# Two heads per attention item and a respaced scan schedule in the mixed stage of a two-layer hybrid trunk

### What does this kernel compute?

```python
shift, scale, gate = split(silu(c) @ ada_w + ada_b, 3)          # per sample, [1024, 3072] weights
p = (rms_norm(x, norm_w) * (1 + scale) + shift) @ w_in
# A: S_t = diag(a_t) S_{t-1} + k_t^T v_t ; o_t = q_t S_t, forward and backward, 4 heads, dk 32, dv 64
# C: 4 query heads, 2 key/value heads, 64 wide: softmax over a band of 3 blocks of 128, 256 context keys, a sink
# D: 4 heads, 64 wide: softmax over 8 x 16 neighbours with a relative bias, and 256 context keys
y = concat(a * silu(a_g), b * silu(b_g), c * silu(c_g), d * silu(d_g)) @ w_out
x = x + gate * y
```

### What was edited?

Attention items hold two heads that sit on partitions 0 to 63 and 64 to 127. Their scores go, alternating, to two neighbouring banks, and one exponential, one mask and one normalisation handle both. The normalisation on VectorE writes an f32 tile, and GpSimd multiplies it by the gate into the output tile. Two score buffers of two banks each take the place of three of one bank, and the ring of exponentials has 7 tiles of two heads instead of 8 of one. In the scan, `z` of step t and `cum` of step t-1 become one unit on one bank, the later phases move one slot back, and a slot places attention chunks and masks between the scan phases. The mixed stage of each layer computes its own gate, in 4 blocks; the shift and scale of layer 1, 8 blocks, move to the output projection of layer 0.

```diff
-NMOD = 16
-RING = 6
+NMOD = 4
+RING = 5
+NPT = 7
...
-        self.ps = [nc.alloc_psum_tensor("psb%d" % i, [128, 512], F32).ap() for i in range(8)]
+        bank = nc.alloc_psum_tensor("psb", [128, 8, 512], F32).ap()
+        self.ps4, self.ps = bank[:, 0:4, :], [bank[:, i, :] for i in range(8)]
...
-        t.PT, t.dn = ar.ring([128, 512], BF16, 8), ar.ring([128, 8], F32, 4)
-        m.blk, m.row4 = ar.get([128, 8, 256], F32), ar.get([2, 256], F32)
+        t.PT, t.dn = ar.ring([128, 2, 512], BF16, NPT), ar.ring([128, 8], F32, 4)
+        t.nrm = ar.ring([128, 4, 64], F32, 2)
...
+        o.mblk, o.mrow = ar.ring([128, 8, 256], F32, 2), ar.get([2, 256], F32)
...
-            for h in range(4):
+            for hg in range(2):
...
+        def chunk(k):
+            nonlocal score
+            if cur and k < len(cur.banks):
+                if k == 0:
+                    cur.s0 = score
+                assert cur.s0 + k == score
+                put('score', cur, k)
+                score += 1
+                masked.append((cur, k))
+
+        def mask():
+            while masked:
+                x, k = masked.pop(0)
+                put('mask', x, k)
+
+        def phase(*todo):
+            for what, back in todo:
+                st = at(t - back)
+                if st is None or what in ('at', 'q4') and not st.full or what == 'os' and not st.first:
+                    continue
+                if what in ('fs', 'fe', 'fr', 'y') and not st.fin:
+                    continue
+                put(what, st)
         for t in range(slots):
+            cur = prev = None
+            if i <= m and t * (m + 1) >= i * slots:
+                if i in early:
+                    put('bias', early[i])
+                cur = items[i] if i < m else None
+                prev = items[i - 1] if i else None
+                i += 1
+            chunk(0)
+            phase(('os', 5), ('fs', 5), ('qk', 2))
+            chunk(1)
+            mask()
+            phase(('at', 3), ('fe', 6))
+            if prev:
+                put('value', prev)
+            chunk(2)
+            mask()
+            if t < n or 0 <= t - 1 < n:
+                put('zc', (at(t), at(t - 1)))
+            phase(('fr', 5), ('q4', 2))
+            chunk(3)
+            mask()
+            phase(('ok', 4), ('y', 6))
+            mask()
+            if t % 5 == 3 and t // 5 < 4:
+                put('mod', t // 5)
+                score += 1
+            if t % 5 == 0 and 1 <= t // 5 <= 4:
+                put('turn', t // 5 - 1)
+                score += 1
+                if t // 5 == 4:
+                    put('gate', 0)
...
-        if s >= 3:
-            e.wait_ge(self.s.t.ex.sem, self.s.t.ex.at(l, s - 2))
-        return self.ps[s % 3]
+        if s >= 2:
+            e.wait_ge(self.s.t.ex.sem, self.s.t.ex.at(l, s - 1))
+        return self.ps4[:, s % 2 * 2:s % 2 * 2 + 2, :]
...
-                for k, blocks in enumerate(it.banks):
-                    bank = self.score_free(e, l, it.s0 + k)
-                    for kt, col, lo, hi in blocks:
-                        mm = e.matmul(bank[:, col:col + (hi - lo) * 128],
+                bank = self.score_free(e, l, it.s0 + k)
+                for kt, col, lo, hi in it.banks[k]:
+                    for h in range(2):
+                        j = slice(h * 64, h * 64 + 64)
+                        mm = e.matmul(bank[:, h, col:col + (hi - lo) * 128],
                                       lhsT=T[pslot(kt // 2)][j, 2 + hg, kt % 2 * 128:kt % 2 * 128 + 128],
                                       rhs=T[pslot(it.p)][j, hg, lo * 128:hi * 128], start=True, stop=True)
-                    mm.then_inc(t.qk.sem, 1)
+                mm.then_inc(t.qk.sem, 1)
...
+                for h in range(2):
+                    V, hv = (v.CV, it.hg) if it.kind == 'c' else (v.DV, 2 * it.hg + h)
+                    for qi in range(2):
+                        bl = [(k, b) for k, blocks in enumerate(it.banks) for b in blocks if b[2] <= qi < b[3]]
+                        o0 = (h * 2 + qi) * 66
+                        for n, (k, (kt, col, lo, hi)) in enumerate(bl):
+                            c0 = col + (qi - lo) * 128
+                            mm = e.matmul(ps[4][:, o0:o0 + 65], lhsT=v.PT[(it.pt0 + k) % NPT][:, h, c0:c0 + 128],
+                                          rhs=V[pslot(kt // 2)][:, kt % 2, hv * 66:hv * 66 + 65],
+                                          start=(n == 0), stop=(n == len(bl) - 1))
                 mm.then_inc(t.pv.sem, 1)
...
+            elif u.what == 'zc':
+                st, pr = u.x
+                zg = ps[5]
+                if pr:
+                    if pr.before:
+                        e.wait_ge(g.ee.sem, g.ee.at(l, pr.n))
+                        if pr.before.f:
+                            e.wait_ge(g.kt.sem, g.kt.at(l, pr.before.f))
+                    self.a_ready(e, l, pr)
+                    e.wait_ge(g.lo.sem, g.lo.at(l, pr.n + 1))
+                if st:
+                    c, d = st.c, st.d
+                    e.matmul(zg[:, 0:128], lhsT=a.LRx[:, c * 128:(c + 1) * 128], rhs=a.Wx[:, d * 128:(d + 1) * 128],
+                             start=True, stop=False)
+                    e.matmul(zg[:, 0:128], lhsT=a.ones[0:1, :], rhs=a.bhl[0:1, 0, d * 128:(d + 1) * 128],
+                             start=False, stop=False)
+                    mm = e.matmul(zg[:, 0:128], lhsT=a.ones[0:1, :], rhs=a.bhl[0:1, 1, d * 128:(d + 1) * 128],
+                                  start=False, stop=True)
+                if pr:
+                    d, r = pr.d, pr.n % RING
+                    if pr.full:
+                        tr, A = zg.bitcast(BF16), self.a_tile(pr)
+                        e.transpose(out=tr[:, 768:896], in_=A[:, 0:128], identity=self.ident_b)
+                        e.transpose(out=tr[:, 896:1024], in_=A[:, 128:256], identity=self.ident_b)
+                    lo, hi = (0, 128) if pr.full else (127, 128) if d == 0 else (0, 1)
+                    for hl in range(2):
+                        e.matmul(zg[:, 128 + lo:128 + hi], lhsT=a.gH[r][:, hl, :], rhs=a.trib[:, d, lo:hi],
+                                 start=(hl == 0), stop=(hl == 1))
+                    for hl in range(2):
+                        mm = e.matmul(zg[:, 256:384], lhsT=a.trib[:, 2 + d, :], rhs=a.gH[r][:, hl, :],
+                                      start=(hl == 0), stop=(hl == 1))
+                mm.then_inc(g.zc.sem, 1)
...
+                i = (it.s0 + k) % 2 * 2
+                e.activation(out=v.PT[b % NPT][:, :, 0:w], in_=self.ps4[:, i:i + 2, 0:w], func=AF.Exp).then_inc(t.ex.sem, 1)
...
+            elif u.what == 'zc':
+                st, pr = u.x
+                zg = ps[5]
+                nzc += 1
+                e.wait_ge(g.zc.sem, g.zc.at(l, nzc))
+                if st:
+                    r = st.n % RING
+                    if st.ring:
+                        e.wait_ge(g.lo.sem, g.lo.at(l, st.ring.n + 1))
+                    e.activation(out=a.eT[st.n % 2], in_=zg[:, 0:128], func=AF.Exp, scale=-1.0).then_inc(c_.sem, c_.up())
+                    ready = c_.n
+                if pr:
+                    q = pr.n % RING
+                    if pr.ring:
+                        e.wait_ge(g.sb.sem, g.sb.at(l, pr.ring.n + 1))
+                    lo, hi = (0, 128) if pr.full else (127, 128) if pr.d == 0 else (0, 1)
+                    e.activation(out=a.Eq[q][:, lo:hi], in_=zg[:, 128 + lo:128 + hi], func=AF.Exp, scale=-1.0 / 16)
+                    if pr.full:
+                        e.activation(out=a.Ek[q], in_=zg[:, 128:256], func=AF.Exp, scale=1.0 / 16)
+                    e.activation(out=a.Eh[q], in_=zg[:, 256:384], func=AF.Exp, scale=-1.0 / 16).then_inc(g.ee.sem, 1)
+                if st:
+                    e.wait_ge(c_.sem, ready)
+                    e.activation(out=a.gS[r], in_=a.eT[st.n % 2], func=AF.Ln, bias=1.0).then_inc(c_.sem, c_.up())
+                    if st.ring:
+                        e.wait_ge(g.zc.sem, g.zc.at(l, st.ring.n + 2))
+                    e.wait_ge(c_.sem, c_.n)
+                    e.activation(out=a.gH[r][:, 0, :], in_=a.gS[r], func=AF.Copy).then_inc(g.hi.sem, 1)
...
-                    e.tensor_tensor(out=d[:, 0:2], in0=ov[:, :, 64], in1=bc(v.es[:, it.h:it.h + 1], [128, 2]),
+                    e.tensor_tensor(out=d[:, 0:4].rearrange("p (h q) -> p h q", q=2),
+                                    in0=ov[:, :, 64].rearrange("p (h q) -> p h q", q=2),
+                                    in1=bc(v.es[:, 2 * it.hg:2 * it.hg + 2].unsqueeze(2), [128, 2, 2]),
                                     op=ALU.add).then_inc(c_.sem, c_.up())
                     e.wait_ge(c_.sem, c_.n)
-                    e.reciprocal(out=d[:, 4:6], in_=d[:, 0:2]).then_inc(c_.sem, c_.up())
+                    e.reciprocal(out=d[:, 4:8], in_=d[:, 0:4]).then_inc(c_.sem, c_.up())
                 else:
```

(125 more changed lines are left out.)

150 lines of the change are left out of this document (57 added, 93 removed).

### Where does the old version spend its time?

One profiled execution on the slowest core, in us unless ns is written; L12 is line 12 of the kernel. 1 busy time (PEld: TensorE's weight loads), 2 busy tenths in 40 slices (PEclk: granted clock), 3 DMA queues, 4 the chain that ended last, 5 costly groups with the idle time before them and its releaser, 6 DMA issues.

```text
span 2419.8 us, 47309 instructions; the slowest of 8 cores (2384.9 to 2419.8 us)
## 1 busy us (share of the span) xinstructions
PE 1795.2 (74%) x12244; PEld 997.3 (41%) x12244; DVE 1300.7 (54%) x3754; ACT 1298.7 (54%) x2959; POOL 939.6 (39%) x1224
## 2 busy tenths in 40 slices
PE   4399989990688898888374883499967278875647
PEld 1254444540355454444342441255545145443523
DVE  0166766763466657767582221267775246575732
ACT  1476767752566665667451221577756556564511
POOL 1134443455355546667304111134452235575101
PEclk8699999995577766666577996699989555555569
DMA  8434433316433322330515877433333711213267
GB/s 284 140 86 93 122 102 94 103 59 187 129 115 102 96 84 77 113 104 23 167 40 190 264 260 250 143 94 99 97 113 114 199 48 52 60 40 84 73 195 240
DMA packets 181142, 298.51 MB, mean 123 GB/s; under 512 B 27330, under 2 KB 133316, under 8 KB 175444
## 3 DMA queue, kind: packets, MB, share of 16 engines
q1 hardware_dynamic: 160324, 222.68, 31.1%
q0 software_dynamic: 20560, 72.79, 9.4%
HBM read 209.54 MB, written 85.89 MB: 122 GB/s over the span
## 4 chain that ended last, share of the span: by engine, by line
PE 51%; DMA 16%; issue 8%; DVE 7%; ACT 7%; POOL 5%; SPq 4%; POOLq 1%; ACTq 0%; DVEq 0%
PE psb L604 18%; PE psb L1203 7%; PE psb L1799 5%; DMA work<-Ymix 5%; PE psb L1221 4%; DMA work<-wp 4%; PE psb L1289 3%; DMA work<-xin 3%; ACT work L1326 2%; PE psb L586 2%; POOL work L1538 2%; PE psb L1262 1%; DMA work<-X 1%; POOL work L1515 1%; ACT work L659 1%
## 5 line engine op out<-in xcount | busy, mean ns | idle before, releaser
L604 PE MATMUL psb<-work 128*128 128x512 bf16 (+2 forms) x2752 | 600.2, 378 | 15.8 <-ACT work L669 15.6
L604 PEld LDWEIGHTS psb<-work 128*128 128x128 bf16 x2752 | 272.2, 99 | 321.1 <-issue 34.7
L1326 ACT ACTIVATE work<-psb 128x512 bf16<-128x512 f32 (+2 forms) x668 | 308.3, 543 | 58.5 <-PE psb L1203 57.3
L1203 PE MATMUL psb<-work 64*128 64x256 bf16 (+1 forms) x1324 | 261.7, 346 | 98.0 <-DMA work<-Gs 73.0
L1203 PEld LDWEIGHTS psb<-work 64*128 64x128 bf16 x1324 | 133.5, 118 | 231.9 <-issue 192.2
L1402 DVE TENSOR_TENSOR work<-work 128x256 bf16<-128x256 bf16 (+2 forms) x288 | 127.9, 461 | 177.5 <-ACT work L1326 176.3
L1515 POOL TENSOR_TENSOR work<-work 128x512 bf16<-128x512 bf16 (+1 forms) x180 | 166.0, 941 | 101.1 <-ACT work L1326 100.5
L1799 PE MATMUL psb<-work 128*128 128x512 bf16 x800 | 191.7, 396 | 0.0
L1221 PE MATMUL psb<-work 128*128 128x65 bf16 x2300 | 145.5, 230 | 57.4 <-POOL work L1515 26.6
L875 POOL TENSOR_TENSOR work<-work 128x384 f32<-128x384 f32 x54 | 59.5, 1102 | 318.4 <-DVE work L798 318.4
L586 PE MATMUL psb<-keep,work 128*128 128x128 f32 x544 | 79.9, 294 | 135.6 <-ACT work L651 112.8
(11 more groups left out here) (170 smaller groups left out, 3585.6 us busy)
## 6 DMA issues: line engine op xcount, KB each, us to landing
work<-xin SPq DMA_DIRECT2D x68, 512.0 KB, 5.7
work<-X SPq DMA_DIRECT2D x50, 512.0 KB, 4.5
work<-wp SPq DMA_DIRECT2D x16, 1552.0 KB, 9.0
work<-ada_w SPq DMA_DIRECT2D x24, 1024.0 KB, 5.7
X<-work POOLq DMA_DIRECT2D x34, 512.0 KB, 6.7
work<-Aqkv SPq DMA_DIRECT2D x53, 256.0 KB, 3.0
work<-Ymix SPq DMA_DIRECT2D x50, 256.0 KB, 4.6
Gs<-work POOLq DMA_DIRECT2D x12, 1024.0 KB, 5.7
```

What stands on the lines that cost most here:

```text
L604: mm = e.matmul(ps[2 + m % 4][:, 0:hi - lo], lhsT=p.hT[i % 3][:, q, :], rhs=p.W[:, q, lo:hi], start=(q == 0), stop=(q == 7))
L1203: mm = e.matmul(bank[:, col:col + (hi - lo) * 128], lhsT=T[pslot(kt // 2)][j, 2 + hg, kt % 2 * 128:kt % 2 * 128 + 128], rhs=T[pslot(it.p)] ...
L1326: e.activation(out=v.PT[b % 8][:, 0:w], in_=ps[(it.s0 + k) % 3][:, 0:w], func=AF.Exp).then_inc(t.ex.sem, 1)
```

### How long did it take before?

| | us |
|---|---|
| median of 3 runs | 2444.84 |
| lowest, highest | 2426.5, 2485.06 |
| the profiled execution, its own time | 2421.3 |
| its span, slowest core | 2419.8 |
| spans of the 8 cores | 2384.9 to 2419.8 |

### Faster or slower?

New time over old: 1.035, so slower.

The changed kernel is slower: 2529.85 us (2497.04 to 2535.71, 4 runs) against 2441.99 us, a ratio of 1.035 with a 95% interval of 1.026 to 1.043.

A forecast was written before the change was run, and what follows sets the result against it. TensorE and the chain through ScalarE and GpSimd were taken to pace both mixed stages. Modulation -10, scores -50 and scan -50 us sum to -110 from about 2435 us: 2325 us, range 2245 to 2410 us.

The forecast's parts named there:

- The scan term: Second mixed stage: waits about 28% of the chain, some 105 us over 380 us; later phases hide most, 50 us counted.
- The score term: Both mixed stages: alternating heads on two row halves might overlap and save 130 us; 50 us counted.
- The modulation term: Moved modulation blocks: first mixed stage -60 us, second +20 us, first output projection +30 us; net about -10 us.
- The -60: First mixed stage: twelve modulation blocks leave, about 5 us of TensorE each, taken to lie on the chain.
- The +30: First output projection: eight blocks enter with 8 MB of loads, 35 us at 242 GB/s, of which 30 counted.
- The stretch read for the second stage: Second mixed stage: taken as 420 us long, TensorE busy 296 us of it at a granted clock of 0.58.
- the normalisation on VectorE moves nothing: VectorE's normalisation, two 279 ns instructions per head, was said to move nothing.
- the prediction's remark that this product adds to GpSimd: The gate product adds to GpSimd, busy 322 of 580 us in the first mixed stage; no separate size given.
- The way to the other side: Heads do not overlap, in-order GpSimd holds back merged scan phase and values, output projection pays 35 us: 2480 us; slower 0.08.

### Why was the prediction wrong?

The prediction was 2325 us (2245 to 2410 us), a gain of 110 us, with a chance of 0.08 for slower; the kernel took 2529.85 us against 2441.99 us.

**The main cause.** In GpSimd's queue the spread queries of the scan (`q4`) stand behind the gate product, a mask and the subtraction that ends the merged scan phase, and TensorE's scan scores (`at`), which need them, stand first among the scan units of the next slot, ahead of the values and the next merged phase. So TensorE waits for work that GpSimd could have done earlier: 152 of 520 us in the first mixed stage, against 14 us before. With `q4` moved straight behind the step that makes its input, and nothing else changed, the kernel took 0.9998 of the time before (interval 0.997 to 1.003) instead of 1.035, and that wait fell to 26 us. The two mixed stages gave back 78 us in that run.

**The scan term failed (-50 us).** The prediction said that moving each phase one slot later hides most of the waits and leaves a loop of about 4 us a slot, that of the merged phase. A slot of the first mixed stage took 7.6 us in the mean, against 7.8 us before. What set it was not the merged phase alone: in the slot of 6.74 us read from the trace, the way from one merged phase to the next also went through `q4`, `at` and the values, since each of these stands in the same queue as a member of the loop. Nor was the subtraction the only thing ahead of `q4`. With `q4` moved ahead of the merged phase, but still behind the gate product and a mask, the wait ahead of `at` stayed at 140 us; with the gate product taken off GpSimd it stayed at 136 us; only ahead of all three did it fall. A slot more of slack between two phases is worth little when the producer stands in its queue behind work that ends late in the slot. The diff held this: GpSimd's order gate product, mask, subtraction, `q4`, and TensorE's order `at`, values, merged phase in the next slot.

**The queue is not the whole of the miss.** The score and scan terms together were -100 us. Against the kernel with only the modulation moved, the items and the schedule cost 52 us in the two mixed stages instead, so they missed by 152 us. The place of `q4` is 78 us of that; with it mended they gained 26 us. The other 74 us no run explains.

**The score term: the mechanism held, the credit did not.** The prediction doubted the overlap of two heads on the two halves of the rows, and credited 50 of 130 us. The overlap is there: eight matmuls take 0.91 us instead of 1.74 at the same granted clock of 0.50, and the 888 score matmuls of the first mixed stage 108 us instead of 167. The Trainium skill, page "TensorEngine Tiling (Array Packing)", section "Theoretical Speedup", lists up to 2x where the small dimension, here the contraction, is at most 64; the trace comes near it with 1.9x. As changed, the gain ended as waiting time of TensorE.

**The modulation term (-10 us) was mis-sized.** With the blocks moved alone in the kernel before, the first mixed stage became 37 us shorter and not 60, the second 19 us longer (20 said), and the output projection 49 us longer (30 said): +31 us, 1.013 of before. The -60 took all of TensorE's time on the blocks for path, which the busy times cited for it do not show; 23 us of it came back as other waits, which no run isolated. The +30 took the bytes at the stage's rate, 4.3 us a block. The stage is a chain of one tile's load, products and sum, and each 1 MB load was issued ahead of a tile's load on that chain, which then landed after 8.4 instead of 4.7 us (medians of eight). That delay alone is about what the bytes cost. The term left out what stands behind it: in the block read from the trace the products after the late load took 5.58 instead of 3.47 us, at a granted clock of 0.61 instead of 1.00, and 1.39 us of TensorE's own work on the block lay on the chain. With six of the eight loads left out the stage fell from 249 to 215 us, 5.7 us a load.

**The stretch read for the second stage was wrong.** The window of 1800 to 2220 us that stood for it held some 80 us of the projection; the stage is 345 us long by the marks of its loads. So TensorE's busy time and clock in it were those of two stages, and the 380 us on which 28% of waits was reckoned were 35 us too many.

**VectorE and GpSimd.** That the normalisation on VectorE moves nothing was not tested by itself. With the gate product moved to VectorE the two mixed stages took 13 us less than as changed, and 14 us less with `q4` out of the way. So the prediction's remark that this product adds to GpSimd held, but its sum gave that no price.

**The way to the other side** was named in part: GpSimd, in order, holding back the scan, and the output projection paying for its loads, 2480 us. It was tied to the heads not overlapping, which was false; the queue and the loads were enough without that.

What stays open: with `q4` moved, TensorE stands 114 us ahead of the values, mostly until a mask of GpSimd ends; with the gate product on VectorE too it is 79 us. No run took that wait away. So the two-head items and the respaced scan, at -7 us in the first and -19 us in the second mixed stage against the kernel with only the modulation moved, show only part of what the 59 us of scores saved in the first stage alone could give. Two score buffers instead of three were not tested either; the wait for them was small as changed (18.6 us of the first stage, 12.0 us before) and 45.1 us with `q4` moved.

### What carries over to other kernels?

When the phases of a loop are respaced, write down for each engine the order of its queue through one whole slot, and follow the loop through every neighbour in a queue, not only through the data; an operation with early inputs and an early consumer belongs ahead of everything that waits. A wait that a profile files under "issue" ahead of a weight load can be the largest of TensorE's waits in a stage, as the 152 us were here: look for what ended just before it. A transfer moved into a stage that is a chain of loads costs the delay of the next load and what that delay brings with it, here 5.7 us a megabyte and not the 4.3 us of its bytes at the stage's mean rate. And a removed wait is worth what does not come back at the next one: of 126 us, 45.

### What did the runs show of the hardware?

Two matmuls of 64 rows each, on partitions 0 to 63 and 64 to 127 and into different banks, run side by side here when they alternate in the list, with nothing else asked for: 0.91 us for eight of 256 columns, against 1.74 us for eight on the same half, both at a granted clock of 0.50.

TensorE's granted clock in the first mixed stage changed with the schedule: on core 6 it was 0.66 before, 0.56 with only the modulation moved, 0.58 as changed, 0.70 with `q4` moved and 0.65 with the gate product on VectorE as well. It did not go by the amount of work: TensorE was busy 330 us as changed (590 to 1120 us) and 323 us with `q4` moved (600 to 1120 us). The 41 us gained in that stage hold the shorter wait and the higher clock, which these runs do not separate.

In the first output projection a 256 KB load issued behind a 1 MB load landed after 8.4 us in the median of eight, instead of 4.7 us for the same tiles without it.
